# Reordering GpSimd's weight sums and re-slotting the loads of a two-matrix FFN product on eight cores

### Which function is being tuned?

```python
def swiglu(h, w_in, w_out):
    hu = h @ w_in                                   # (1280 x 1024) @ (1024 x 5632)
    a, u = hu[..., :D_FF], hu[..., D_FF:]           # D_FF = 2816
    return (jax.nn.silu(a) * u) @ w_out             # (1280 x 2816) @ (2816 x 1024)

def macaron_ffn(x, mod, base, g, w_in, w_out):
    h = adaln_norm(x, g, mod, base)
    return x + 0.5 * mod_vec(mod, base + 2) * swiglu(h, w_in, w_out)
```

### What does the change do?

GpSimd's order in a pair becomes `sums_of(2i+1)`, `sums_of(2i+2)`, `context_sums(i)`, `latent_sums(i)`, and SP's store of the context sums moves from S3 of the pair's second group to A21 of the next group, between `raw_second` and `raw_third`. In the second product the three full-row slots serve x = 0 alone; from n = 11 on each is cut into two half-row slots, six in all, and SP loads `w2raw` three steps ahead, behind `gated_load(n)`. `graw` has a third slot. The gate vectors are loaded at n = 13 and 15, the Fourier table in four quarters at n = 24 to 27 (its split moves from n = 12 and 14 to 37 and 39), the small tables at n = 40, the pieces of x one at a time, and GpSimd adds them later. At the hand-over `lo_to(2)` and `hi_to(2)` stand ahead of the last near tile, and two of the five last gatings ahead of strip 3.

```diff
-AGAIN_AT = {14: (0, 1, 2, 3), 29: (4,), 32: (5, 6, 7), 34: (8,), 62: (9,), 63: (10,), 64: (11,), 65: (12,), 67: (13,), 72: (14, 15), 74: (16, 17), 75: (18,)}
-ADDED_AT = {26 + j: j for j in range(NQ)}
-ADDED_AT.update({60 + j: NQ + j for j in range(NQ)})
+AGAIN_AT = {18: (0,), 19: (1,), 20: (2,), 21: (3,), 29: (4,), 31: (5,), 33: (6,), 35: (7,), 37: (8,), 63: (9,), 64: (10,), 65: (11,), 66: (12,), 67: (13,),
+            73: (14, 15), 74: (16, 17), 75: (18,)}
+ADDED_AT = {30: 0, 31: 1, 32: 2, 33: 3, 34: 4, 64: 5, 65: 6}
+W2_SLOTS = 6
...
+        W2_AT = (RING, GB + 20480, RING + 4096)
+        w2rows = [at(f"w2rows{s}", off, [P, D]) for s, off in enumerate(W2_AT)]
+        w2raw = [at(f"w2raw{s}", W2_AT[s // 2] + 2048 * (s % 2), [P, NT]) for s in range(W2_SLOTS)]
-        graw = [at(f"graw{s}", GB + 15360 + 2560 * s, [P, HT]) for s in range(2)]
+        graw = [at(f"graw{s}", off, [P, HT]) for s, off in enumerate((GB + 15360, GB + 17920, POOL + 40960))]
...
+        def w2_slot(n):
+            return 2 * (n % 3) if n < NPAIR else (n - 7) % W2_SLOTS
+        def w2_before(n):
+            if n < NPAIR:
+                return n - 3
+            return (9, 10, 8)[w2_slot(n) // 2] if n < NPAIR + W2_SLOTS else n - W2_SLOTS
...
                 if second and i < NPAIR - 1:
                     if op == "S2":
                         context_raw(i)
-                    if op == "S3":
-                        context_sums(i)
                 if not second and i > 0:
                     if op == "A11":
                         raw_second(i - 1)
                     if op == "A21":
+                        context_sums(i - 1)
                         raw_third(i - 1)
...
             def product_load(n):
-                    sp.wait_ge(pr_lo, 2 * (n - 3) + 1)
-                    if n - 3 < NPAIR:
-                        sp.wait_ge(w_sum, w2_summed(n - 3))
+                    sp.wait_ge(pr_lo, 2 * w2_before(n) + 1)
+                    if w2_before(n) < NPAIR:
+                        sp.wait_ge(w_sum, w2_summed(w2_before(n)))
             def gated_load(n):
-                if n < 2:
+                if n < 3:
                     sp.wait_ge(w_used, OP["A22", NGRP - 1] + 1)
                 else:
-                    sp.wait_ge(pr_lo, 2 * (n - 2) + 2)
+                    sp.wait_ge(pr_lo, 2 * (n - 3) + 2)
...
             for n in range(NSTEP):
-                product_load(n)
+                if n < NPAIR:
+                    product_load(n)
                 gated_load(n)
+                for m in (range(2 * n - 9, 2 * n - 7) if n in (10, 11) else (n + 3,) if NPAIR < n < NSTEP - 3 else ()):
+                    product_load(m)
...
-                if n == 6:
+                if n in (13, 15):
+                    s = (n - 13) // 2
                     sp.wait_ge(vec_saved, 16)
...
-                if n == 7:
-                    sp.wait_ge(w_used, NOP)
-                    sp.dma_start(dft_f, chunks(T["dft_pos"])).then_inc(dft_in, 16)
-                if n == 16:
+                if n in (24, 25, 26, 27):
+                    if n == 24:
+                        sp.wait_ge(w_used, NOP)
+                    z = 2 * (n - 24)
+                    sp.dma_start(dft_f[:, z:z + 2, :], chunks(T["dft_pos"])[:, z:z + 2, :]).then_inc(dft_in, 16)
+                if n == 40:
...
-            hi_to(1)
+            hi_to(2)
             near_high(3)
             hi_to(4)
...
-            lo_to(1)
+            lo_to(2)
             near_shifted(3)
-            lo_to(2)
             sums_out(6)
             lo_to(3)
-            gated_out(6, range(NQ))
+            gated_out(6, (0, 1))
             lo_to(4)
+            gated_out(6, (2, 3, 4))
...
             for i in range(NPAIR):
                 sums_of(2 * i + 1)
+                if i < NPAIR - 1:
+                    sums_of(2 * i + 2)
                 context_sums(i)
                 if i < NPAIR - 1:
-                    sums_of(2 * i + 2)
                     latent_sums(i)
```

More of the change, by code:

```diff
@@ L250, in build @@
         dgn = at("dgn", GB + 33792, [P, 5, P])
-        tok_sq = at("tok_sq", POOL + 40960, [P, D])
+        tok_sq = [at(f"tok_sq{s}", off, [P, D]) for s, off in enumerate((RING + 12288, POOL + 40960))]
         tok_ss = at("tok_ss", SMALL + 320, [P, NKT])
@@ L357, in build @@
         landed = [sem(f"landed{s}") for s in range(NKT)]
-        late_in, w2_in, g_in, x_again_in = landed[0:3], landed[3:6], landed[6:8], landed[8:10] + landed[0:2]
+        late_in, g_in, x_again_in = landed[0:3], landed[6:8] + landed[2:3], landed[8:10] + landed[0:2]
         cols_turned = sem("cols_turned"); cols_set = sem("cols_set"); cond_set = sem("cond_set")
@@ L389, in build @@
         ada_in = strip_in + [sem(f"ada_in{s}") for s in range(NEARLY * KD - RAWS - DEEP)]
+        w2_in = landed[3:6] + ada_in[RAWS + DEEP:]
         strip_hi = sem("strip_hi"); strip_split = sem("strip_split"); strip_used = sem("strip_used")
@@ L462, in w2_plain, with w2_landed, g_landed @@
             x, i = divmod(n, NPAIR)
-            return w2sum[i][:, :] if x == 2 else w2raw[n % 3][:, 0:NT]
+            return w2sum[i][:, :] if x == 2 else w2rows[n % 3][:, 0:NT] if x == 0 else w2raw[w2_slot(n)][:, :]
+        def w2_slot(n):
[4 more added lines that the diff above has]
+            return (9, 10, 8)[w2_slot(n) // 2] if n < NPAIR + W2_SLOTS else n - W2_SLOTS
+        def w2_landed(n):
+            return w2_in[w2_slot(n)], 16 * (2 + sum(1 for m in range(n) if w2_slot(m) == w2_slot(n)))
+        def g_landed(n):
+            before = 1 + (len(range(2, NHALF * KD, 3)) if n % 3 == 2 else 0)
+            return g_in[n % 3], 16 * (before + n // 3 + 1)
         def x_piece(j):
@@ L632, in _ @@
                     sums_second(NPAIR - 1)
[L633 removed]
+                if n in (13, 15):
+                    s = (n - 13) // 2
                     sp.wait_ge(vec_saved, 16)
[L635 to L641 removed]
+                    sp.dma_start(bc_gate1[s][:, :], vec_scr[(4 + s) * KD:(5 + s) * KD, :].rearrange("k n -> (k n)").partition_broadcast(P)).then_inc(gate1_in, 16)
+                if n in (24, 25, 26, 27):
[4 more added lines that the diff above has]
+                if n == 40:
                     for dst, name in ((cosT, "rope_cos"), (sinT, "rope_sin"), (cosQ, "rope_cos_own"), (sinQ, "rope_sin_own"), (chan_f, "dft_chan")):
@@ L1348, in tok_norm @@
                 act.wait_ge(x1_set, 2 * NQ + pos + 1)
-                act.activation(tok_sq[:, :], acc[:, t, :], ACT.Square, accum_out=tok_ss[:, t:t + 1]).then_inc(tok_root, 1)
+                act.activation(tok_sq[pos // NQ][:, :], acc[:, t, :], ACT.Square, accum_out=tok_ss[:, t:t + 1]).then_inc(tok_root, 1)
                 act.wait_ge(tok_root, 2 * (NKT + pos) + 1)
@@ L2185, in w2_sums @@
                 x, i = divmod(n, NPAIR)
-                kept, loaded = w2sum[i][:, :], w2raw[n % 3][:, 0:NT]
-                pool.wait_ge(w2_in[n % 3], 16 * (n // 3 + 2))
+                kept, loaded = w2sum[i][:, :], w2rows[n % 3][:, 0:NT] if x == 0 else w2raw[w2_slot(n)][:, :]
+                pool.wait_ge(*w2_landed(n))
                 if n == 0:
@@ L2195, in w2_sums @@
                 if x == 0:
-                    less(kept, w2raw[n % 3][:, NT:D], loaded).then_inc(w_sum, 1)
+                    less(kept, w2rows[n % 3][:, NT:D], loaded).then_inc(w_sum, 1)
                 elif x == 2:
@@ L2228, in _ @@
                 w2_sums(n)
-            for j in range(2 * NQ, 3 * NQ):
+            for j in range(7, 3 * NQ):
                 residual(j)
```

29 lines of the change are left out of this document (13 added, 16 removed).

### What did one profiled run look like?

The page is one execution under the profiler, slowest core; times in us unless marked ns, Lnnn a source line. Parts: engine busy times, 40 slices in busy tenths (PEclk is TensorE's granted clock), DMA queues, the critical chain, the costliest instruction groups (busy, mean ns, idle before and its releaser), DMA issues.

```text
span 1311.5 us, 16426 instructions; the slowest of 8 cores (1279.7 to 1311.5 us)
## 1 busy us (share of the span) xinstructions
PE 1215.3 (93%) x6053; PEld 1013.0 (77%) x6053; DVE 851.0 (65%) x1137; ACT 513.6 (39%) x781; POOL 351.4 (27%) x266
## 2 busy tenths in 40 slices
PE   6898999999999999999998898999989898978996
PEld 4286888888888888787786787888778887866875
DVE  4676665556666667555555556458786747888876
ACT  7462212222221313212222533333455436666764
POOL 0123341424334243332434135336332100000000
PEclk8899878889999999898999999999999999997998
DMA  9601433434334354554648856555664523478994
GB/s 294 219 32 60 132 95 105 135 91 150 101 121 128 112 182 128 153 166 121 181 127 270 255 169 203 163 180 169 182 197 121 159 84 96 144 238 269 312 323 157
DMA packets 132851, 213.90 MB, mean 163 GB/s; under 512 B 9764, under 2 KB 60324, under 8 KB 132772
## 3 DMA queue, kind: packets, MB, share of 16 engines
q1 hardware_dynamic: 132576, 212.78, 52.4%
q10 hardware_dynamic: 164, 0.06, 0.0%
q0 software_dynamic: 32, 0.02, 0.0%
HBM read 187.04 MB, written 25.78 MB: 162 GB/s over the span
## 4 chain that ended last, share of the span: by engine, by line
PE 51%; DVE 13%; DMA 12%; issue 10%; POOL 8%; ACT 5%; SPq 1%; DVEq 0%; POOLq 0%; ACTq 0%
PE ps L699 15%; PE ps L700 15%; PE ps L701 15%; DMA g_scr<-a 3%; DMA strip<-in_w_ffn_out_dram 3%; POOL w2raw L2129 3%; DVE slo L1901 2%; DMA w2raw<-in_w_ffn_out_dram 2%; PE ps L830 1%; PE ps L708 1%; DMA g_scr<-aX 1%; DVE late_acc L1775 1%; POOL raw L2129 1%; DMA strip<-in_w_ffn_in_dram 1%; ACT shi L1399 1%
## 5 line engine op out<-in xcount | busy, mean ns | idle before, releaser
L1575 DVE TENSOR_TENSOR w_low<-raw,w_high 128x512 fp32r<-128x512 f32 x172 | 137.6, 803 | 153.3 <-ACT w_high L1200 151.9
L1200 ACT ACTIVATE w_high<-raw 128x512 fp32r<-128x512 f32 x172 | 107.1, 629 | 324.2 <-PE ps L701 209.8
L699 PE MATMUL ps<-W2H,gH 128*128 128x512 f32 x385 | 152.1, 395 | 12.7 <-DVE gL L1604 8.1
L1901 DVE TENSOR_TENSOR slo<-strip,shi 128x1024 fp32r<-128x1024 f32 x118 | 144.6, 1252 | 25.2 <-ACT shi L1399 24.5
L701 PE MATMUL ps<-W2H,gL 128*128 128x512 f32 x385 | 151.1, 392 | 0.0
L700 PE MATMUL ps<-W2L,gH 128*128 128x512 f32 x385 | 151.0, 392 | 0.0
L1399 ACT ACTIVATE shi<-strip 128x1024 fp32r<-128x1024 f32 x118 | 122.7, 1057 | 45.3 <-PE ps L701 26.3
L1604 DVE TENSOR_TENSOR W2L<-w2raw,W2H 128x512 fp32r<-128x512 f32 x66 | 59.9, 908 | 85.0 <-ACT W2H L1324 84.9
L699 PE MATMUL ps<-Ch,w_high 128*128 128x256 f32 x352 | 101.1, 287 | 0.6 <-DVE w_low L1575 0.6
L701 PE MATMUL ps<-Ch,w_low 128*128 128x256 f32 x352 | 101.2, 288 | 0.0
L700 PE MATMUL ps<-Cl,w_high 128*128 128x256 f32 x352 | 101.1, 287 | 0.0
(11 more groups left out here) (343 smaller groups left out, 2955.5 us busy)
## 6 DMA issues: line engine op xcount, KB each, us to landing
late_w<-in_w_ada_dram SPq DMA_DIRECT2D x112, 256.0 KB, 3.0
graw<-g_scr SPq DMA_DIRECT2D x77, 320.0 KB, 3.4
raw<-in_w_ffn_in_dram SPq DMA_DIRECT2D x22, 1024.0 KB, 6.6
strip<-in_w_ffn_in_dram SPq DMA_DIRECT2D x44, 512.0 KB, 12.6
g_scr<-a SPq DMA_DIRECT2D x77, 256.0 KB, 3.4
w2raw<-in_w_ffn_out_dram SPq DMA_DIRECT2D x66, 256.0 KB, 3.7
strip<-in_w_in_dram SPq DMA_DIRECT2D x32, 512.0 KB, 4.4
strip<-in_w_ffn_out_dram SPq DMA_DIRECT2D x22, 512.0 KB, 10.6
```

The source lines that it names most:

```text
L699: pe.matmul(out, lh, rh, start=start, stop=False, skip_group_check=shared)
L1200: act.activation(w_high[j % SLOTS][:, :, :], block_of(op, g), ACT.Copy).then_inc(w_hi, 1)
L1575: dve.tensor_tensor(w_low[j % SLOTS][:, :, :], block_of(*OPS[j]), w_high[j % SLOTS][:, :, :].bitcast(F32), ALU.subtract).then_inc(w_lo, 1)
L1901: dve.tensor_tensor(slo[split_of(p)[0]][:, :], strip[raw_of(p)[0]][:, :], shi[split_of(p)[0]][:, :].bitcast(F32), ALU.subtract).then_inc(s ...
```

### How long did it take before?

| | us |
|---|---|
| median of three runs | 1302.72 |
| the runs | 1300.25, 1303.29, 1302.72 |
| the profiled execution | 1313.1 |
| its span on the slowest core (core 2), first to last instruction | 1311.5 |
| spans of cores 0 to 3 | 1293.1, 1283.7, 1311.5, 1305.1 |
| spans of cores 4 to 7 | 1291.2, 1279.7, 1303.0, 1296.2 |
| mean granted TensorE clock of cores 0 to 3 | 0.974, 0.973, 0.944, 0.951 |
| mean granted TensorE clock of cores 4 to 7 | 0.972, 0.974, 0.950, 0.953 |
| TensorE busy on core 2 | 1215.3 (93% of the span) |
| VectorE, ScalarE, GpSimd busy on core 2 | 851.0, 513.6, 351.4 |

### Did it help?

New time over old: 0.9917, so faster.

| | before | changed |
|---|---|---|
| median of all runs shown with this result, us | 1302.45 | 1338.71 |
| the runs, us | 1300.25, 1303.29, 1302.72, 1302.17 | 1289.98, 1384.81, 1292.62, 1386.90 |
| ratio of the comparable runs | | 0.9917, interval 0.9890 to 0.9944 |
| profiled execution, slowest core | 1311.5 (core 2) | 1288.2 (core 7) |

By the ratio the change is worth 0.0083 x 1302.45 = 10.8 us (7.3 to 14.3), a time of 1291.6 us. The forecast was 1286, its range 1276 to 1297.

The account below looks back on a forecast made before the run. TensorE, busy 93% of the span on the slowest core, was taken as the bound, so only its idle or low-clock stretches could be won. Gains 21.5 - 2 - 3 = 16.5 us; 1302.7 - 16.5 = 1286 us, range 1276 to 1297.

Parts of the forecast that it names:

- rival A: Second product's opening: last pair's stores and GpSimd's queued sums set it, gaining about 2, not 8.7; 1293 us; 0.18 with Rival C.
- Rival C: First product: the later context sums and store cost the upper bound, 8.5 us; time 1293; chance 0.18 together with rival A.
- Part 1: First pair of the first product: GpSimd's new order starts sums 2.9 us earlier; gain 4.2 us with clock.
- Part 2: Opening of the second product: moving gate vectors and table out of the transfer-bound stretch gains 8.7 us.
- Parts 3 and 4: Second product's two `acc` waits: slots, earlier loads and single pieces of x gain 4.6 us at step 33, 0.8 at the other.
- Part 5: Hand-over: the new order removes most of TensorE's waits of 1.67 and 1.90 us; gain 3.2 us.
- Its price of 1.5 us: Hand-over, by the shared SBUF read rule: another subtraction stretches beside GpSimd, so the gain is 1.7, net sum 1.5 less.
- Part 6: Later pairs of the first product: context sums and their store coming later cost 2 us, bounds 0 to 8.5.
- the 2.88: TensorE's wait of 2.88 us in a later pair; such waits growing by near a microsecond would show Part 6 wrong in size.
- Part 7: Metric: another core may be slowest, with smaller stalls at second-product steps 6 to 33; 3 us taken off, bounds 0 to 8.
- Rival B: Second product: denser matmuls bring the clock to 0.80, costing 28 us, so slower at 1314 us; chance 0.05.

Follow-up runs that it names:

- e8: The kernel before with only the other loads (gates, Fourier table, small tables, pieces of x) spread as in the change; 1.0033 of the kernel before.
- e10: The changed kernel with the spreading of the other loads undone, the new slots kept; 1.0001 of the kernel before.
- e4: The changed kernel with the store of the context sums moved behind the two first stores of the latent sums; 1.0022 of the kernel before.
- e5: The changed kernel with GpSimd's old order in the first product, the store of the context sums left at its later place; 0.9821 of the kernel before.
- e11: The changed kernel with the two first stores of the latent sums one operation earlier for the first six pairs; 0.9787 of the kernel before.
- e1: The kernel before with only GpSimd's new order in the first product and the later store of the context sums; 1.0085 of the kernel before.
- e6: The changed kernel itself, run again on another chip beside the kernel before; 0.9916 of the kernel before.

### Why was the prediction right, and where only by balance?

The time, 1291.6 us, fell inside the range, 5.6 above the forecast. It lies where the forecast's own range (1279 to 1292) meets that of rivals A and C (1291 to 1298), so the number alone doesn't tell them apart; the runs do. Its steps, one by one:

- **Part 1, the first pair: right.** 4.2 us forecast; the stage is 3.5 shorter by the four cores, and TensorE keeps an idle time of 1.61 us where the forecast left 1.2. GpSimd starts on `w_low`, as the step said.
- **Part 2, the opening: right.** 8.7 forecast on core 2, 8.6 measured there in block 0 (7.2 in the mean of the cores). The sign, no `gL` wait above 1 us, was missed by little: one of 1.5 is left. e8 and e10 show that the spread loads are the cause, and rival A falls: slots alone leave 46.4.
- **Parts 3 and 4: right in sum, wrong in the split.** The slots clear blocks 2 and 3, so the three pieces of x that went out in one go weren't what held step 33: e8 spreads them and keeps 41.5 us. Block 5, which no part names, needs slots and spread together. Parts 2 to 4 were 14.1 us; the second product is 14.1 shorter, on cores other than the forecast's (17.4 on core 2).
- **Part 5, the hand-over: right, a little small.** 3.2 forecast, 4.4 measured. The rule of the Trainium skill, "SBUF — State Buffer", section "Who interferes with whom", was right about the duration, as the subtraction of 2.32 us beside GpSimd's additions shows. Its price of 1.5 us didn't come: nobody waits for that subtraction, and what TensorE still pays is 0.91 us for `Hl` (0.58 before).
- **Part 6, the context sums later: the step that failed.** 2 us taken, 10.8 measured (6 to 11 by the runs). Its sign came true: the waits of the kind of the 2.88 grew by 0.8 us each. What it had left out is twofold. It priced a store of 0.94 us in flight, and in the sum that store costs nothing (e4, e5); what costs is the new order with it. Up to 425 us GpSimd's sums collide with VectorE's late pieces, a `late_w` load in SyncE's order waits for these, and the store that ScalarE needs stands behind the load (e11). The sentence that "the four new sums ahead of the context sums are other work that was there before" looked at how much GpSimd does and not at what VectorE does in the same microseconds. And behind 425 us, where 7.8 of the 10.8 lie, the clock behind the longer waits wasn't priced; which of order and store makes them longer there is open. Rival C named the place and nearly the size (8.5); it had 0.18 together with A.
- **Part 7, the slowest core: not needed as it was put.** Cores 0, 1, 4 and 5 gain 4.9 to 8.3 us each, smaller stalls or not. The 3 us set aside stood, by luck, for another loss: 5.2 us behind the hand-over. There the stretch from the first Fourier product to the attention takes 78 to 83 us by core, before and after, and goes with the clock. The same place on core 0, before and then changed:

```profile
1075.00:1080.00 5.00, 4.85 (x29) 4.08 (x28) 4.65 (x6) 3.13 (x5) 0.00 (x0) 1.00 0.50 125
```

```profile
1065.00:1070.00 5.00, 5.00 (x16) 4.23 (x17) 3.88 (x5) 1.76 (x2) 0.00 (x0) 0.50 0.44 124
```

A granted clock of 0.50 (1.2 GHz) behind idle times that are alike in both kernels. Why more cores fell to 83 in the changed kernel is open; medians of this last stage are 277.6 to 284.1 over all kernels run, with cores that overlap.

- **Rival B, the clock:** not on the chip of the result (1.00 from 840 to 880), but on the chip of e1 to e4, where the dense second product had 0.89 and gave 5.0 us. The chance of 0.05 was for one chip. Its price was too small: the earlier trace rows set a core with idle time of its own (145.21 us busy of 150) beside one without, which gave 9.9% at 0.80; in the gapless stretch above, 0.89 alone cost 10.9%.

The sum of gains was 21.5 and came to 22.0; the costs were 5 and came to 16. So the gains were right and the costs three times too small; that the time is still inside the range is owed to the width of the range and not to the sum.

### What carries over to other kernels?

When work moves on GpSimd, look at what VectorE does in the microseconds that it moves into, not only at what GpSimd has to do; and follow the stretched instruction to whatever load waits for it, because in a queue that keeps its order everything behind that load is late too. A store that another engine needs belongs ahead of a load that waits for something slow, which here was worth 13 us of the first product (e11 against e6), more than the whole change. When two kernels differ, cut the stage in time before naming a cause: a sum of nothing (e5) can be a gain in one half and a loss in the other. Two halves of a change can each be useless alone (e8, e10), so a half that shows nothing is not yet a half to drop.

### What was not expected of the hardware?

One chip granted the same gapless second product 0.89 where another gave 1.00, and took 284.6 us for what took 268.7; a gain in idle time is worth less on the first. And VectorE and GpSimd stretched each other's instructions to about twice their time: a late piece of 0.74 us took 1.77 when it began beside one of GpSimd's sums, and a context sum of 0.46 us took 0.91.
